# Forty-four matrix products of eleven forms added behind the last product of a two-block transformer kernel

## The diff under test

Behind the product called "summed", the last of the TensorE program, 44 products are added that write `banks[5]`, eleven forms of four each. Ahead of them stands one wait, for the squares of the last quarter tile. In order the forms are: four stationary tiles, each product for itself; the same four accumulated; one stationary tile four times; a stationary tile 112 wide; a stationary tile with an element stride of 2; a moving operand in two pieces of 256; a moving operand of one column, repeated 512 times; bfloat16 operands; a moving operand with an element stride of 2; 256 moving columns in float32r; 256 moving columns in float32. Nothing reads the bank afterwards, and no signal is attached to these products.

```diff
--- before.py
+++ after.py
@@ -2271,6 +2271,37 @@
         e.matmul(t, diag, buf[0][:, 1, :], start=False, stop=True).then_inc(*prod("summed"))
 
 
+        spare = banks[5]
+        e.wait_ge(*square.at("d", 3, 1, 1))
+        weights = wh[:, 4, 0, :]
+        both = wh[:, 4]
+        for n in range(4):
+            e.matmul(spare, tokens(xth, n, 0), weights, start=True, stop=True)
+        for n in range(4):
+            e.matmul(spare, tokens(xth, n, 0), weights, start=n == 0, stop=n == 3)
+        for n in range(4):
+            e.matmul(spare, tokens(xth, 4, 0), weights, start=True, stop=True)
+        for n in range(4):
+            e.matmul(spare[0:112], tokens(xth, n, 0)[:, 0:112], weights, start=True, stop=True)
+        for n in range(4):
+            e.matmul(spare, xth[:, n, :].rearrange("p (r two) -> p r two", two=2)[:, :, 0], weights,
+                     start=True, stop=True)
+        for n in range(4):
+            e.matmul(spare.rearrange("p (a b) -> p a b", a=2), tokens(xth, n, 0), both[:, :, 0:256],
+                     start=True, stop=True)
+        for n in range(4):
+            e.matmul(spare, tokens(xth, n, 0), weights[:, 0:1].to_broadcast([128, 512]), start=True, stop=True)
+        for n in range(4):
+            e.matmul(spare, junk[:, 0:128], junk, start=True, stop=True)
+        for n in range(4):
+            e.matmul(spare, tokens(xth, n, 0), both.rearrange("p a (b two) -> p (a b) two", two=2)[:, :, 0],
+                     start=True, stop=True)
+        for n in range(4):
+            e.matmul(spare[:, 0:256], tokens(xth, n, 0), weights[:, 0:256], start=True, stop=True)
+        for n in range(4):
+            e.matmul(spare[:, 0:256], hres[:, 0, 128 * n:128 * n + 128], hres[:, 0, 0:256], start=True, stop=True)
+
+
     programs = (sync, scalar, vector, gpsimd, tensor)
     for program in programs:
         program(Rehearsal())
```

## The program it belongs to

```python
        hn = rmsnorm(x, norm_ffn_pre[l])
        u = jnp.square(jax.nn.relu(jnp.einsum('bsd,df->bsf', hn, w_up[l])))
        y = jnp.einsum('bsf,fd->bsd', u, w_down[l])
        x = x + rmsnorm(y, norm_ffn_post[l])
    return x
```

## The kernel as it stood

| | before |
|---|---|
| measured time, median of 3 | 2577.6 us (2576.97 to 2577.77) |
| profiled execution, its own time | 2578.31 us |
| its span | 2576.6 us |
| PE (TensorE matmul) busy | 2568.8 us (100% of the span), 11503 instructions |
| PEld (weight load) busy | 2129.6 us (83%) |
| DVE (VectorE) busy | 1601.4 us (62%) |
| ACT (ScalarE) busy | 1232.3 us (48%) |
| chain that ended last | PE 98%, DMA 1% |

### Its profile

One profiled execution on the slowest core, in us unless ns is written; L12 is line 12 of the kernel. 1 busy time (PEld: TensorE's weight loads), 2 busy tenths in 40 slices (PEclk: granted clock), 3 DMA queues, 4 the chain that ended last, 5 costly groups with the idle time before them and its releaser, 6 DMA issues.

```text
span 2576.6 us, 29181 instructions
## 1 busy us (share of the span) xinstructions
PE 2568.8 (100%) x11503; PEld 2129.6 (83%) x11503; DVE 1601.4 (62%) x1858; ACT 1232.3 (48%) x1479; POOL 34.7 (1%) x56
## 2 busy tenths in 40 slices
PE   9999999999999999999999999999999999999999
PEld 7888888888888888888888888888888888888887
DVE  5646565566665666676866876556575565565565
ACT  6554443444555555455544444444464344444443
POOL 1000000000000000000000000000010000000000
PEclk9999999999999999999999999999999999999999
DMA  7766766666777777777555877666566576676674
GB/s 266 217 190 208 207 204 193 200 205 196 215 217 198 210 210 198 221 227 217 169 185 168 224 215 215 203 200 198 191 212 216 193 209 211 190 215 207 197 220 151
DMA packets 534793, 527.41 MB, mean 205 GB/s; under 512 B 294896, under 2 KB 297824, under 8 KB 534656
## 3 DMA queue, kind: packets, MB, share of 16 engines
q1 hardware_dynamic: 531856, 518.09, 66.4%
q0 software_dynamic: 2384, 6.93, 1.1%
q10 hardware_dynamic: 416, 0.52, 0.1%
HBM read 488.24 MB, written 2.10 MB: 190 GB/s over the span
## 4 chain that ended last, share of the span: by engine, by line
PE 98%; DMA 1%; ACT 0%; DVE 0%; issue 0%; SPq 0%; ACTq 0%
PE bank L1933 32%; PE bank L1934 32%; PE bank L1935 32%; PE bank L2082 1%; PE bank L2071 1%; DMA t_stage<-in_a_w_in_dram 1%; PE bank L2061 1%; DMA t_hres<-in_x_dram 0%; PE bank L2142 0%; PE bank L2129 0%; PE bank L2162 0%; PE bank L2155 0%; PE bank L1995 0%; PE bank L2004 0%; PE bank L2017 0%; PE bank L2010 0%
## 5 line engine op out<-in xcount | busy, mean ns | idle before, releaser
L1050 DVE TENSOR_TENSOR t_wl<-t_stage,t_wh 128x1024 fp32r<-128x1024 f32 x912 | 1106.4, 1221 | 791.7 <-ACT t_wh L561 789.5
L561 ACT ACTIVATE t_wh<-t_stage 128x1024 fp32r<-128x1024 f32 x913 | 960.5, 1058 | 999.9 <-PE bank L1935 985.7
L1933 PE MATMUL bank<-t_wl,t_xth 128*128 128x512 f32 x2480 | 972.1, 392 | 1.0 <-ACT t_vreg L624 0.5
L1935 PE MATMUL bank<-t_wh,t_xtl 128*128 128x512 f32 x2480 | 965.2, 389 | 0.0
L1934 PE MATMUL bank<-t_wh,t_xth 128*128 128x512 f32 x2480 | 965.1, 389 | 0.0
L1933 PEld LDWEIGHTS bank<-t_wl,t_xth 128*128 128x128 f32 x2480 | 465.7, 188 | 97.6 <-ACT t_vreg L624 0.9
L1935 PEld LDWEIGHTS bank<-t_wh,t_xtl 128*128 128x128 f32 x2480 | 465.6, 188 | 96.9
L1934 PEld LDWEIGHTS bank<-t_wh,t_xth 128*128 128x128 f32 x2480 | 465.7, 188 | 95.7 <-issue 0.2
L1933 PE MATMUL bank<-t_wl,t_yth 128*128 128x512 f32 x1026 | 399.2, 389 | 0.0
L1934 PE MATMUL bank<-t_wh,t_yth 128*128 128x512 f32 x1026 | 398.7, 389 | 0.0
L1935 PE MATMUL bank<-t_wh,t_ytl 128*128 128x512 f32 x1026 | 398.7, 389 | 0.0
(11 more groups left out here) (304 smaller groups left out, 943.8 us busy)
## 6 DMA issues: line engine op xcount, KB each, us to landing
t_stage<-in_a_w_in_dram SPq DMA_DIRECT2D x192, 512.0 KB, 4.2
t_stage<-in_w_in_dram SPq DMA_DIRECT2D x178, 512.0 KB, 4.3
t_stage<-in_b_w_in_dram SPq DMA_DIRECT2D x128, 512.0 KB, 4.3
t_stage<-in_w_up_dram SPq DMA_DIRECT2D x128, 512.0 KB, 4.0
t_stage<-in_w_down_dram SPq DMA_DIRECT2D x128, 512.0 KB, 4.1
t_stage<-in_a_w_out_dram SPq DMA_DIRECT2D x64, 512.0 KB, 4.2
t_ytl<-t_pool SPq DMA_DIRECT2D x128, 128.0 KB, 3.1
t_stage<-in_b_w_out_dram SPq DMA_DIRECT2D x32, 512.0 KB, 5.0
```

Of the source, the lines that this page charges most:

```text
L561: e.activation(wh[:, j % N_SPLIT], stage[:, j % N_STAGE], ACT.Copy).then_inc(*hi(j))
L1050: e.tensor_tensor(low, src, high.bitcast(F32), ALU.subtract).then_inc(*lo(j))
L1933: e.matmul(o, h, w_l, start=start, stop=False)
L1935: return e.matmul(o, l, w_h, start=False, stop=stop)
```

## Timing with the edit

The kernel needs nearly the same time, 0.3% more.

| | before | after |
|---|---|---|
| median, 7 runs of each | 2577.01 us (2576.78 to 2577.90) | 2584.94 us (2584.66 to 2585.92) |
| ratio | 1 | 1.003, 95% interval 1.002 to 1.004 |
| profiled execution, its own time | 2578.31 us | 2584.66 us |
| its span | 2576.6 us | 2582.9 us |

The kernel is slower by 7.9 us. The before median of the first three runs was 2577.6 us; over seven runs it is 2577.0. (A slip in the description of the kernel before: VectorE updates seven of the eight output tiles, one of them in two halves, not seven and a half.)

The account below looks back on a forecast made before the run. TensorE bounds the kernel up to its last product, then the stores set the end. Added products (10.6 us) end TensorE near 2583.5, 6.9 us past the old span: 2577.6 + 6.9 + 0.4 = 2584.9 us, range 2583.6 to 2588.2.

Parts of the forecast that it names:

- That the stores hide the first part: End of the kernel: stores close the old span at 2576.6 us; TensorE, ending near 2583.5, runs only 6.9 us beyond.
- the wait in front of the products is met at once: Ahead of the added products: its squares came before the scale behind the last needed product, so it is already met.
- nothing else is disturbed: Behind the last needed product: the change removes nothing, delays no reader; added products run beside the copy and stores.
- The sum of 10.6 us for the added products: TensorE's queue end: 8.2 us for nine forms, 0.4 for 256 float32r columns, 2.0 for float32, 10.6 us together.
- the term that priced the first nine forms alike at 0.227 us: First nine added forms, four products each: 36 x 0.227 = 8.2 us.
- an upward case for both strided forms: The eight added products with strided operands: at twice the price they add 1.8 us, giving 2586.7 us.
- its term: Added float32 form with 256 columns: four products at 0.49 us each, 2.0 us.
- The form with 256 float32r columns: Added form with 256 float32r columns: four products at 0.11 us each, 0.4 us.
- The allowance of 0.4 us for the closing of the program: Behind the last added product: 0.4 us added for the program to close.
- the starting point: Whole kernel before the change: the median of 2577.6 us, to which the forecast increases were added.
- the strided term: Added form with strided moving operand: priced like the other first nine forms, at 0.227 us a product.
- the small chance given to the 1.2 GHz level: Added products at the lower clock level: 10.6 us more, about 2595.5 us; chance 0.05.

## Looking back

### Why the prediction was right, and which terms were off

**The main cause.** The kernel became 7.9 us slower (2577.0 to 2584.9 us) because the end of the program passed from the stores to TensorE's queue. Before, 3.7 us lay between the end of the last needed product and the end of the span: copy, store, landing. With the 44 products behind it they were 11.5 us: 11.3 us of products and 0.2 us of closing. 11.5 - 3.7 = 7.8 us. The first 3.7 us less the closing, about 3.5 us, are free. Up to 2.75 us this was measured: with only the first twelve of the products, 2.75 us of TensorE work, the kernel took 2576.84 us against 2576.94 us. The rest follows from what is beyond, which costs its full time: with all 44 in the plain float32r form, 10.0 us of work, the kernel took 2583.50 us, 6.6 us more than before.

**That the stores hide the first part: right.** The prediction compared TensorE's end with the end of the span, not the products' own time with zero. Added work costs its own time only where nothing else is being waited for. With the same 44 ahead of the last needed product the kernel took 2586.97 us, 2.0 us more than behind it, since the copy and the last store can't start until they are done.

**That the wait in front of the products is met at once: right.** The first added product streams directly behind the last needed one, at 2571.40.

**That nothing else is disturbed: right.** ACT and DVE have the same busy time within 0.1 us, and the last store was issued 0.67 us behind the last needed product in both traces (2573.54 - 2572.87 and 2572.07 - 2571.40).

**The sum of 10.6 us for the added products: 0.7 too small.** The step that missed is the term that priced the first nine forms alike at 0.227 us, 8.2 us in all. Eight of them came to 7.3 us. The ninth, whose moving operand has an element stride of 2, took 1.80 us for four instead of 0.91; with all 44 in that form each took 0.451 us and the kernel 2593.58 us, with the same 44 contiguous 0.228 us and 2583.50 us. The doubling stood in the prediction as an upward case for both strided forms; it was true of one. The stationary operand with the same stride cost 0.93 us for four against 0.92. The float32 form was 0.3 us cheaper than its term (1.73 instead of 2.0). The term was 1.46 us divided by three, the recorded length of the three products ahead of the last needed one that nothing reads. In the run with the 44 ahead of the last needed product the same three have a length of 1.46 us too, but fill only 1.29 us of the chain, 0.43 us each; the record of a row is longer than what it costs by 0.17 us, and that was divided among three products and then counted four times. The form with 256 float32r columns was priced at 0.11 us, 0.4 for four, and took 0.48.

**The allowance of 0.4 us for the closing of the program was 0.2, and the starting point, the median of 2577.6 us over three runs, was 0.6 high.** With the short sum these nearly cancel: an increase of 7.3 us was forecast and 7.9 measured, and the time of 2584.9 us is met more closely than its terms are. A total that fits is no proof of its parts; the strided term was out by a factor of two, and that the total came so close is luck.

**The clock: the small chance given to the 1.2 GHz level was not drawn.** The granted clock was 1.00 through all the added products. In the trace before it was 0.51 from 2574.5 on, after 1.6 us with no product; here no such pause exists. That the missing pause kept the clock up is not shown, since in the run with the 44 ahead it stayed at 1.00 through a pause of 3.1 us.

The Trainium skill's page "TensorE: Matmul & The Clock Gate", section "Wait — 56ns, not 53.3ns?", gives 215.7 ns from start to start for 512 columns with the array warm. The bfloat16 form here took 0.88 us for four behind the last needed product and 0.88 us ahead of it, 0.22 us each, which agrees; the float32r form took 0.228 us, 0.012 us more than that figure.

### What to carry to other kernels

Work that nothing waits for, put behind the last needed instruction of an engine, costs only what it runs beyond the last store's landing: find that shadow first (3.7 us here, of which 2.75 us were filled for nothing), then add up the work by its rows. Do not take the last link of the chain of waits for the cause of the end when a store is still in flight; compare the engine's end with the last bytes moved and with the end of the span. Give each operand layout its own price: a moving operand that skips every other element cost twice as much here, a stationary one nothing.

### What the runs showed of the hardware that was not expected

- **A moving float32r operand with an element stride of 2 streams at half the rate.** 512 columns took 0.451 us each over 44 products and 0.228 us when contiguous; the stationary operand with the same stride took 0.93 us for four against 0.92, and its loads 0.89 us against 0.88. The Trainium skill's page "SBUF — State Buffer", section "Door 1: The DMA port swizzle", says that two hits on a 16-byte line are enough for full bandwidth, so that four fp32 elements can be strided over for free. By that rule two float32r elements of each line should have streamed at full rate. The trace disagrees for TensorE's moving operand, and the measurement decides. Why it doubles stays open. It is not the wider reach of the operand: the form in two pieces of 256 reads from the same two halves of `wh` for 0.91 us. Nor is it the price of float32: a float32 product of 512 columns shows as two entries and took 0.87 us in the chain, the strided one shows as one entry. Whether a larger stride costs more, or bfloat16 behaves so, was not tried.
- **Three layouts cost nothing extra:** a moving operand in two pieces of 256 (0.91 us for four), one column repeated 512 times (0.87 us), and a stationary tile 112 wide (0.92 us).
- **The last store lands 0.6 us sooner when it is alone:** 2.0 us after its issue with the 44 products ahead of it, 2.6 us in the five other traces, where it follows the stores of the other tiles closely. That their traffic is the cause was not tested by itself.
- **The clock did not fall after three idle microseconds in one trace:** with the 44 products ahead of the last needed one it was still 1.00 in the last stretch, 2584.0 to 2584.8, though the last product ended at 2581.74. Before, it was 0.51 from 2574.5 to 2575.0, 1.6 us after the last product. What makes the difference is not shown.

```profile
2584.00:2584.80 0.80, 0.00 (x0) 0.00 (x0) 0.00 (x0) 0.00 (x0) 0.00 (x0) 1.00 0.00 0
```
